# Four banks for the output projection, one block's outputs behind a gate, earlier first loads, another order between the layers

## The chip, the cores and the metric

One Trainium2 chip, eight cores, all running the same program on their own part of the tokens; no core talks to another. The metric is the device time of the slowest core in microseconds. Three executions of the kernel before took 2097.74, 2097.83 and 2098.78 us.

## The reference

Two layers over x (2, 8192, 1024) in float32. Cut to what matters here:

```python
for l in range(2):
    h = rms_norm(x, norm1[l])
    z = h @ w_in[l]                 # pool | q | k | v | sgu u | sgu v | three gates
    y_a = pool_mixer(x_pool, ...) @ w_proj_a[l]
    q, k = rope(rms_norm(q)), rope(rms_norm(k))
    y_b = swa_attention(q, k, v, sinks[l]) @ w_proj_b[l]      # blocks of 128, band of two
    y_c = spatial_gating(u_s, v_s, ...) @ w_proj_c[l]         # chunks of 128
    g = sigmoid(gates)
    merged = g[0] * y_a + g[1] * y_b + g[2] * y_c
    x = x + merged @ w_out[l]
    h = rms_norm(x, norm2[l])
    up = causal_dwconv(h @ w_up[l], conv_w[l], conv_b[l])     # width 3
    gate, val = split(up)
    x = x + (silu(gate) * val) @ w_down[l]
```

## The kernel before

Each core owns 2048 tokens and computes a halo of 384 in front of them. Features lie on the partitions, tokens on the free axis. Every layer has two stages. The mixer stage runs over NMT = 6 tiles of up to 384 tokens (tile 0 is short, 260 columns in layer 0 and 258 in layer 1). The FFN stage runs over NFT = 5 tiles of about 449 tokens.

Every engine has its own instruction list, written out by hand, and the engines meet only at semaphores. Within a mixer tile the output features are worked off in eight chunks c = 0 to 7 of 128. For each chunk TensorE computes three gates (`gate`, banks 0 and 1) and three branch projections (`branch`, banks 6 and 7), ScalarE takes the tanh of the gates, VectorE multiplies and adds into `merged`. Between them stand the steps of the next tile's blocks of 128 tokens, at most three, started at c = 0, 2 and 4. For the block started at c: `tm` (its projections with Wsx, Wq and Wkv, banks 2 and 3 in turn, the ring T) at c, `tr` and `qk` (transposes and scores, banks 4 and 5 in turn, the ring S) at c + 1, `pv` at c + 2 and `fin` at c + 4. `fin` transposes the attention output and computes the pooled channels into one S bank, and the spatial gating into the other; ScalarE copies the first (`attnT`, then `diffT`), VectorE reads the second (`sgt`). `pv` always takes both S banks, 4 and 5. At c = 6 and 7 the sums of squares of the norm of the tile after the next go into a T bank.

After the eight chunks comes the output projection, `wout`, eight times: 8 matmuls into bank 6 or 7, then VectorE multiplies by 0.5 and adds into `xr`. VectorE does four chunks of the norm ahead of the first add, and one more behind each of the first four adds. The small pool map `wp` of the next tile stands behind projection 2. `take(b)` makes TensorE wait until the last reader of bank b is done.

At the start of the program three pieces of x are loaded by SP's queue: `xnp` (the halo's first 256 tokens, norm `n_pre(0)`), `xr` (tile 0, `n_mix(0, 0)`) and `xw1` (tile 1). The second waits until Wkv has landed, the third until Wq has. POOL's queue issues Wsx, Wkv, Wq (`load_tm`), masks, Wu and eight Wgp; ahead of the first it waits until six of the eight chunks of `xnp` have landed. ScalarE's queue loads the small constants (`posi`, `invf`, `vecs`, `rows`), all on one semaphore, which VectorE awaits ahead of the preparation of the angles for sine and cosine.

Between the layers, the last five steps of layer 0's FFN (`down` 2 to 7: 22 matmuls each, an add on VectorE, a store) are interleaved with the first blocks of layer 1: `tm` of blocks 0 to 3, scores, `pv`, `fin`, and the norm `n_mix(1, 1)`. ScalarE's first `fin` of layer 1 waits until the stores of `down` 5 and 6 have landed.

Of the kernel before, what the change touches and what calls it, by code (L numbers as in the profile page):

```python
# [42 lines left out]
PRE = (4, 2)  # L43

DBANK = (6, 7, 0, 1, 6, 7, 6, 7)
J0 = (0, 19)
NJOB = (19, 18)
Q0 = (0, 18)
# [52 lines left out]
def n_mix(l, tau):  # L101
    return 12 * l + 1 - l + tau
# [6 lines left out]
class Mem:  # L109


    def __init__(self, nc, st):
# [3 lines left out]
        def sem(name):  # L116
            return st.enter_context(nc.semaphore(name))
# [138 lines left out]


        self.d_cp = sem("d_consts_pool")
        self.d_cs = sem("d_consts_first")
        self.d_cr = sem("d_consts_rows")  # L260
        self.d_ab = sem("d_consts_layer")
# [78 lines left out]
def tensor_program(nc, m):  # L340
# [138 lines left out]
    def gate(l, tau, c, n):  # L479
        T, w = NMT * l + tau, tile_cols(l, tau)  # L480
        G = 24 * T + 3 * c + n
        b = G % 2
        take(b)
        if n == 0:
            t.wait_ge(m.d_gp[c], 16 * (l + 1))
        for kc in range(8):
            i = t.matmul(ps[:, b, 0:w], lhsT=m.Wgp[c][:, n * 8 + kc, :], rhs=m.hM[tau % 2][:, kc, 0:w], start=(kc == 0), stop=(kc == 7))  # L487
        i.then_inc(m.t_g, 1)
        held[b] = (m.a_g, G + 1)
# [18 lines left out]

    def wout(l, tau, c):
        T, w = NMT * l + tau, tile_cols(l, tau)  # L510
        b = 6 + (32 * T + 24 + c) % 2
        take(b)
        if c == 0:
            t.wait_ge(m.v_g, 40 * T + 40)
        t.wait_ge(m.d_out[c], 16 * (l + 1))
        for kc in range(8):
            i = t.matmul(ps[:, b, 0:w], lhsT=m.Wout[c][:, kc, :], rhs=m.merged[:, kc, 0:w], start=(kc == 0), stop=(kc == 7))  # L517
        i.then_inc(m.t_wo, 1)
        held[b] = (m.v_wo, 8 * T + c + 1)
# [56 lines left out]
    for l in range(2):  # L576
        for tau in range(NMT):
            nxt = tile_jobs(l, tau + 1) if tau + 1 < NMT else []
            start = {2 * k: o for k, o in enumerate(nxt)}
            for c in range(9):  # L580
                j0, j1, j2, j4 = (start.get(c - k) for k in (0, 1, 2, 4))
                if c >= 8:

                    if j4 is not None:
                        fin(l, j4)
                    continue
                if c == 1 and nxt:
                    u(l, tau + 1)
                if c % 2 == 0:
                    if j0 is not None:  # L590
                        tm(l, j0, 0, 2)
                    if j4 is not None:
                        fin(l, j4)
                    if j0 is not None:
                        tm(l, j0, 2, 3)
                    gate(l, tau, c, 0)
                    if j2 is not None:
                        pv(l, j2)
                    gate(l, tau, c, 1)
                    branch(l, tau, c, 0)  # L600
                    gate(l, tau, c, 2)
                    branch(l, tau, c, 1)
                    branch(l, tau, c, 2)
                else:
                    gate(l, tau, c, 0)
                    gate(l, tau, c, 1)
                    if j1 is not None:
                        tr(l, j1)
                    gate(l, tau, c, 2)
                    if j1 is not None:  # L610
                        qk(l, j1, 0)
                    branch(l, tau, c, 0)
                    branch(l, tau, c, 1)
                    branch(l, tau, c, 2)
                    if j1 is not None:
                        qk(l, j1, 1)
                if tau + 2 <= NMT and c >= 6:
                    norm(n_mix(l, tau + 2), 4 * (c - 6), 4 * (c - 5), nextT() if c == 6 else None)
            for c in range(8):
                wout(l, tau, c)  # L620
                if nxt and c == 2:
                    wp(l, tau + 1)
        for f in range(NFT):
            for j in range(NJ):
                up(l, f, j)
                if 13 <= j < 21 and (f + 1 < NFT or l == 0):
                    norm(n_ffn(l, f + 1) if f + 1 < NFT else n_pre(1), j - 13, j - 12, 5)
            for c in range(2):
                down(l, f, c, 0, 19)
            for c in range(2):  # L630
                down(l, f, c, 19, NJ)
            if f + 1 < NFT or l == 1:
                for c in range(2, 8):
                    down(l, f, c, 0, NJ)
            else:

                tm(1, 0, 0, 3)
                tm(1, 1, 0, 3)
                down(l, f, 2, 0, NJ)
                tr(1, 0)  # L640
                tm(1, 2, 0, 3)
                tr(1, 1)
                qk(1, 1, 0)
                down(l, f, 3, 0, NJ)
                qk(1, 1, 1)
                tm(1, 3, 0, 3)
                tr(1, 2)
                down(l, f, 4, 0, NJ)
                pv(1, 1)
                qk(1, 2, 0)  # L650
                qk(1, 2, 1)
                u(1, 0)
                tr(1, 3)
                down(l, f, 5, 0, NJ)
                pv(1, 2)
                qk(1, 3, 0)
                qk(1, 3, 1)
                norm(n_mix(1, 1), 0, 8, nextT())
                down(l, f, 6, 0, NJ)
                down(l, f, 7, 0, NJ)  # L660
                fin(1, 1)
                pv(1, 3)
                fin(1, 2)
                fin(1, 3)
                wp(1, 0)


def scalar_program(nc, m):
# [125 lines left out]
        a.wait_ge(m.v_cv, 4 * v + 3)  # L794
        a.activation(out=m.acc[:, v % 3, 0, 0:w], in_=m.acc[:, v % 3, 0, 0:w], func=AF.Silu).then_inc(m.a_sl, 1)  # L795

    a.dma_start(out=m.posi[:], in_=m.posw_d).then_inc(m.d_cs, 16)
    a.dma_start(out=m.invf[:], in_=m.invf_d).then_inc(m.d_cs, 16)
    for l in range(2):
        a.dma_start(out=m.vecs[:, l], in_=m.vecs_d[l]).then_inc(m.d_cs, 16)  # L800
        a.dma_start(out=m.rows[:, l], in_=m.rows_d[l]).then_inc(m.d_cs, 16)
    a.wait_ge(m.v_ini, 1)
    squares(n_pre(0), 0, 8)
    rsqrt(n_pre(0))

    a.wait_ge(m.v_ini, 2)
    for k in range(2):
        a.activation(out=m.esink[:, k, :], in_=m.esink[:, k, :], func=AF.Exp).then_inc(m.a_ini, 1)
    a.wait_ge(m.v_ini, 12)
# [35 lines left out]
    for l in range(2):  # L845
# [55 lines left out]
        if l == 0:  # L901
            for o in range(2):
                tm(1, o)
                tm_kv(1, o)
                tm_v(1, o)
            tr(1, 0)
            tm(1, 2)
            tr(1, 1)
            tm_kv(1, 2)
            tm_v(1, 2)  # L910
            exp(1, 1, 0)
            tm(1, 3)
            exp(1, 1, 1)
            tr(1, 2)
            tm_kv(1, 3)
            tm_v(1, 3)
            exp(1, 2, 0)
            u(1, 0)
            exp(1, 2, 1)
            tr(1, 3)  # L920
            exp(1, 3, 0)
            exp(1, 3, 1)

            squares(n_mix(1, 1), 0, 8)
            rsqrt(n_mix(1, 1))
            for k in (1, 2):
                a.wait_ge(m.d_fs[k], 16 * ((8 * NFT - 1 - k) // 3 + 1))
            fin(1, 1)
            fin(1, 2)
            fin(1, 3)  # L930
            wp(1, 0)


def vector_program(nc, m):
# [6 lines left out]
    v.memset(m.ones[:], 1.0)  # L941
    v.memset(m.cst[:, 0:1], -0.5)
    v.memset(m.cst[:, 1:2], EPS).then_inc(m.v_ini, 1)
    v.wait_ge(m.d_cs, 16 * 6)
    v.tensor_copy(out=m.posf[:], in_=m.posi[:]).then_inc(m.v_ini, 1)
    ang, tk, rr, r2 = (b4(m.trig[:, k, :], NBLK) for k in range(4))
    v.wait_ge(m.v_ini, 2)
# [190 lines left out]
    def wout(l, tau, c):  # L1138
        T, w = NMT * l + tau, tile_cols(l, tau)
        v.wait_ge(m.t_wo, 8 * T + c + 1)  # L1140
        v.wait_ge(m.d_xr[c], 16 * (T + 1))
        v.scalar_tensor_tensor(out=m.xr[:, c, 0:w], in0=ps[:, 6 + (32 * T + 24 + c) % 2, 0:w], scalar=0.5, in1=m.xr[:, c, 0:w],  # L1142
                               op0=ALU.mult, op1=ALU.add).then_inc(m.v_wo, 1)

    def tap(l, f, j, gv, k):
# [29 lines left out]
            v.tensor_scalar(out=x[:, 0:130], in0=x[:, 0:130], scalar1=m.hv, scalar2=None, op0=ALU.mult).then_inc(m.v_hv, 1)  # L1175

    ones_column()
    norm(n_pre(0), 0, 8)
    v.wait_ge(m.a_ini, 4)
    first_keys(0)  # L1180
# [39 lines left out]
    for l in range(2):  # L1220
# [51 lines left out]
        for f in range(NFT):  # L1272
# [16 lines left out]
            v.memset(m.hM[1][:, :, 0:126], 0.0)  # L1289
            norm_first()  # L1290
            ones_column()
            down(l, f, 0)
            down(l, f, 1)
            first_keys(1)
            block_in(1, 1)
            normed(1, 1)
            normed_v(1, 1)
            down(l, f, 2)
            block_in(1, 2)
            normed(1, 2)  # L1300
            normed_v(1, 2)
            mask(1, 1, 0)
            down(l, f, 3)
            mask(1, 1, 1)
            causal_sgu(1)
            block_in(1, 3)
            pv(1, 1)
            normed(1, 3)
            normed_v(1, 3)
            down(l, f, 4)  # L1310
            mask(1, 2, 0)
            mask(1, 2, 1)
            down(l, f, 5)
# [1 line left out]
            mask(1, 3, 0)  # L1315
            mask(1, 3, 1)
            down(l, f, 6)
            down(l, f, 7)

            v.wait_ge(m.t_tm, 3 * (J0[1] + 2))  # L1320
            norm(n_mix(1, 1), 0, 8)
            fin(1, 1)
            pv(1, 3)
            fin(1, 2)
            fin(1, 3)


def gpsimd_program(nc, m):
# [30 lines left out]
    def load_dn(l, c):  # L1359
# [3 lines left out]
    p.wait_ge(m.p_ini, 1)  # L1363
    p.affine_select(out=m.ident[:], in_=m.ident[:], pattern=[[-1, 128]], compare_op=ALU.not_equal, fill=1.0, base=0,
                    channel_multiplier=1).then_inc(m.p_ini, 1)

    for c in range(6):
        p.wait_ge(m.d_xn[n_pre(0) % 3][c], 16)
    load_tm(0)
    p.dma_start(out=m.maskc[:], in_=m.maskc_d).then_inc(m.d_cp, 16)  # L1370
    p.dma_start(out=m.maskp[:], in_=m.maskp_d).then_inc(m.d_cp, 16)
# [69 lines left out]
def sync_program(nc, m):  # L1441
# [19 lines left out]
        y.dma_start(out=m.xf[:, r % 3, 0:w], in_=m.xin[l][1][c, :, t0:t0 + w]).then_inc(m.d_fr[r % 3], 16)  # L1461

    load_xn(n_pre(0), m.xw_d, -384, 256)

    y.wait_ge(m.d_kv, 16)
    load_xn(n_mix(0, 0), m.xw_d, tile_start(0, 0), tile_cols(0, 0))
    y.wait_ge(m.d_q, 16)
    load_xn(n_mix(0, 1), m.xw_d, tile_start(0, 1), tile_cols(0, 1))
    for l in range(2):
# [178 lines left out]
```

## Time and profile before

| | |
|---|---|
| median of 3 executions | 2097.83 us |
| the profiled execution | 2101.37 us |
| its span, slowest of 8 cores | 2100.3 us (2092.1 to 2100.3) |
| TensorE busy | 1921.6 us, 91% |
| VectorE busy | 1394.7 us, 66% |
| ScalarE busy | 993.0 us, 47% |
| POOL busy | 168.1 us, 8% |
| chain that ended last | PE 75%, DVE 9%, issue 7%, ACT 5%, DMA 2% |

PE is TensorE, DVE VectorE, ACT ScalarE. The chain is followed back from the last instruction to what released each step; the share of an engine in it is the time in which that engine's work set the end.

### The profile page before, as it was taken

Reading aid. Unit: us, or ns where it says so; the run is one execution under the profiler, and the core shown is the slowest. Engines: PE = TensorE matmul, PEld = TensorE weight load, DVE = VectorE, ACT = ScalarE, POOL = GpSimd, SP = SyncE. Lnnn points to the kernel's source line nnn. Section 1 sums busy time; section 2 is a strip of 40 time slices with the busy share of each in tenths; the row PEclk is TensorE's granted clock in tenths of the full one; section 3 lists DMA queues with packets and bytes.
Section 4 is the critical chain, followed back from the end, with each engine's and each line's share of the span. In section 5 each row is a group of like instructions: output and inputs, shape, how many; then the busy total and the mean of one; then the engine's idle time right before and its main releaser. Section 6 shows DMA issues by size and latency. Waiting matters only on the chain.

```text
span 2100.3 us, 38161 instructions; the slowest of 8 cores (2092.1 to 2100.3 us)
## 1 busy us (share of the span) xinstructions
PE 1921.6 (91%) x11829; PEld 1072.8 (51%) x11829; DVE 1394.7 (66%) x2657; ACT 993.0 (47%) x1829; POOL 168.1 (8%) x154
## 2 busy tenths in 40 slices
PE   3688999999999999999996889989998999999999
PEld 1355555554555555555543455545556655555555
DVE  3565666656577868585883566566665859596775
ACT  3544544545344536363643445454442636364452
POOL 3120000101210000000111000000012100000000
PEclk9699999999999999999998899999999999999999
DMA  9932111121996111111676120111248950303111
GB/s 161 160 61 82 31 61 57 35 91 32 196 184 124 63 49 58 54 54 53 127 137 134 34 81 31 61 35 57 81 82 161 191 138 2 99 6 94 35 32 54
DMA packets 110529, 172.13 MB, mean 82 GB/s; under 512 B 11264, under 2 KB 81152, under 8 KB 110336
## 3 DMA queue, kind: packets, MB, share of 16 engines
q0 software_dynamic: 31856, 63.41, 18.7%
q1 hardware_dynamic: 77616, 105.86, 16.4%
q8 instruction: 103, 1.69, 0.3%
q14 instruction: 90, 0.74, 0.1%
q10 hardware_dynamic: 864, 0.43, 0.1%
HBM read 198.43 MB, written 34.64 MB: 111 GB/s over the span
## 4 chain that ended last, share of the span: by engine, by line
PE 75%; DVE 9%; issue 7%; ACT 5%; DMA 2%; DVEq 0%; SPq 0%; ACTq 0%; POOL 0%; POOLq 0%
PE ps L530 29%; PE ps L542 15%; PE ps L487 10%; PE ps L392 8%; PE ps L517 5%; PE ps L505 2%; PE ps L368 2%; ACT ex L743 2%; PE ps L465 1%; DVE th L1122 1%; PE ps L414 1%; DVE hM L983 1%; DMA xr<-xw 1%; PE ps L427 1%; DVE ro L1052 1%
## 5 line engine op out<-in xcount | busy, mean ns | idle before, releaser
L530 PE MATMUL ps<-hF,Wup 128*128 128x451 bf16 (+3 forms) x3520 | 650.3, 343 | 0.0
L1154 DVE SCALAR_TENSOR_TENSOR acc<-ps,vecs_s,acc 128x449 f32<-128x449 f32 (+3 forms) x880 | 531.3, 651 | 47.3 <-ACT acc L788 42.9
L788 ACT ACTIVATE acc<-ps,vecs_s 128x449 f32<-128x449 f32 (+3 forms) x440 | 308.5, 703 | 452.4 <-PE ps L530 447.4
L530 PEld LDWEIGHTS ps<-hF,Wup 128*128 128x128 bf16 x3520 | 343.1, 97 | 293.7
L487 PE MATMUL ps<-hM,Wgp 128*128 128x384 bf16 (+3 forms) x2304 | 381.7, 315 | 7.1 <-ACT th L778 7.1
L542 PE MATMUL ps<-gT,Wdn 128*128 128x449 bf16 (+3 forms) x1760 | 321.4, 344 | 0.0
L487 PEld LDWEIGHTS ps<-hM,Wgp 128*128 128x128 bf16 x2304 | 219.8, 98 | 131.2 <-issue 17.0
L542 PEld LDWEIGHTS ps<-gT,Wdn 128*128 128x128 bf16 x1760 | 171.9, 98 | 146.8 <-issue 3.1
L1122 DVE SCALAR_TENSOR_TENSOR th<-th,ps 128x384 f32<-128x384 f32 (+3 forms) x288 | 149.3, 518 | 141.1 <-PE ps L505 107.1
L778 ACT ACTIVATE th<-ps 128x384 f32<-128x384 f32 (+3 forms) x288 | 131.9, 464 | 198.2 <-PE ps L487 188.0
L1172 DVE TENSOR_TENSOR xf<-ps,xf 128x449 f32<-128x449 f32 (+3 forms) x80 | 46.9, 596 | 178.0 <-PE ps L542 156.9
L1336 POOL TENSOR_TENSOR sm<-sm,cst 128x14 f32<-128x14 f32 (+1 forms) x37 | 91.8, 2481 | 787.1 <-DVE sm L1038 776.1
L517 PE MATMUL ps<-merged,Wout 128*128 128x384 bf16 (+3 forms) x768 | 125.4, 321 | 26.8 <-DVE xr L1142 20.2
L1164 DVE TENSOR_TENSOR gT<-acc 128x449 bf16<-128x449 f32 (+3 forms) x220 | 130.1, 591 | 7.5 <-ACT acc L795 6.1
L795 ACT ACTIVATE acc<-acc 128x449 f32<-128x449 f32 (+3 forms) x220 | 120.0, 546 | 9.8 <-DVE acc L1154 9.8
L517 PEld LDWEIGHTS ps<-merged,Wout 128*128 128x128 bf16 x768 | 75.1, 100 | 73.7 <-issue 34.2
L1031 DVE TENSOR_REDUCE sm<-sqr 128x10 f32<-128x640 f32 x35 | 28.7, 820 | 100.3 <-ACT sqr L712 100.3
L1142 DVE SCALAR_TENSOR_TENSOR xr<-ps,xr 128x384 f32<-128x384 f32 (+3 forms) x96 | 50.3, 524 | 48.3 <-PE ps L517 48.2
L743 ACT ACTIVATE ex<-ps 128x512 bf16<-128x512 f32 x140 | 76.8, 605 | 11.5 <-PE ps L414 10.5
L414 PE MATMUL ps<-qT,kT 64*128 64x512 bf16 x140 | 44.0, 396 | 38.8 <-ACT ex L743 23.1
L392 PE MATMUL ps<-Wq,hM 128*128 128x512 bf16 x280 | 71.3, 401 | 2.8 <-DMA Wq<-wq 2.3
L505 PE MATMUL ps<-attnT,Wgp 128*128 128x384 bf16 (+3 forms) x384 | 73.0, 313 | 0.0
(139 smaller groups left out, 1703.2 us busy)
## 6 DMA issues: line engine op xcount, KB each, us to landing
Wup<-wup POOLq DMA_DIRECT2D x44, 512.0 KB, 25.4
Wgp<-wgp POOLq DMA_DIRECT2D x16, 1024.0 KB, 24.7
x<-xr SPq DMA_DIRECT2D x72, 192.0 KB, 2.0
Wdn<-wdn POOLq DMA_DIRECT2D x16, 704.0 KB, 21.7
xr<-xw SPq DMA_DIRECT2D x40, 192.0 KB, 3.8
xna<-x SPq DMA_DIRECT2D x40, 192.0 KB, 3.9
xr<-x SPq DMA_DIRECT2D x40, 192.0 KB, 3.7
xn<-x SPq DMA_DIRECT2D x32, 225.5 KB, 4.2
```

The lines of the kernel that those rows point to most:

```text
L392: i = t.matmul(ps[:, b, 0:w], lhsT=h[:, kc, tb:tb + 128], rhs=W[:, kc, 0:w], start=(kc == 0), stop=(kc == 7))
L487: i = t.matmul(ps[:, b, 0:w], lhsT=m.Wgp[c][:, n * 8 + kc, :], rhs=m.hM[tau % 2][:, kc, 0:w], start=(kc == 0), stop=(kc == 7))
L517: i = t.matmul(ps[:, b, 0:w], lhsT=m.Wout[c][:, kc, :], rhs=m.merged[:, kc, 0:w], start=(kc == 0), stop=(kc == 7))
L530: i = t.matmul(ps[:, b, 0:w], lhsT=m.Wup[j][:, gv, kc, :], rhs=m.hF[:, kc, 0:w], start=(kc == 0), stop=(kc == 7))
L542: i = t.matmul(ps[:, b, 0:w], lhsT=m.Wdn[c][:, j, :], rhs=m.gT[:, j, 0:w], start=(j == 0), stop=(j == NJ - 1))
L743: a.activation(out=m.ex[:, 2 * kb + grp, :], in_=ps[:, m.b_qk[Q][2 * kb + grp], :], func=AF.Exp, scale=0.125).then_inc(m.a_qk, 1)
L778: a.activation(out=m.th[G % 5][:, 0:w], in_=ps[:, G % 2, 0:w], func=AF.Tanh, scale=0.5).then_inc(m.a_g, 1)
L788: a.activation(out=m.acc[:, v % 3, gv, 0:w], in_=ps[:, (2 * v + gv) % 5, 2:2 + w], func=AF.Identity, scale=m.vecs[:, l, 62 + ch * 3 + 2:62 ...
L795: a.activation(out=m.acc[:, v % 3, 0, 0:w], in_=m.acc[:, v % 3, 0, 0:w], func=AF.Silu).then_inc(m.a_sl, 1)
L1122: v.scalar_tensor_tensor(out=th, in0=th, scalar=1.0, in1=ps[:, 6 + (32 * T + 3 * c + n) % 2, 0:w], op0=ALU.add, op1=ALU.mult).then_inc(m.v ...
L1154: v.scalar_tensor_tensor(out=acc, in0=ps[:, (2 * q + gv) % 5, k:k + w], scalar=m.vecs[:, l, 62 + ch * 3 + k:62 + ch * 3 + k + 1], in1=acc, ...
L1164: v.tensor_tensor(out=m.gT[:, j, 0:w], in0=m.acc[:, q % 3, 0, 0:w], in1=m.acc[:, q % 3, 1, 0:w], op=ALU.mult).then_inc(m.v_mu, 1)
```

## The change

The output projection goes around banks 6, 7, 2, 3 (`OBANK`). At c = 6, where no new block starts, `fin` stands behind the chunk's first gate on TensorE; the lists of the other engines are as before there. At the start POOL no longer waits for x, SP issues `xr` without waiting for Wkv, and the constants for the angles have a semaphore of their own. Between the layers the lists of TensorE, ScalarE and VectorE are in another order. The number of matmuls, elementwise instructions and bytes is the same.

```diff
+OBANK = (6, 7, 2, 3)
...
     def wout(l, tau, c):
-        b = 6 + (32 * T + 24 + c) % 2
+        b = OBANK[c % 4]
         take(b)
...
                 if c % 2 == 0:
                     if j0 is not None:
                         tm(l, j0, 0, 2)
-                    if j4 is not None:
+                    if j4 is not None and j0 is not None:
                         fin(l, j4)
                     if j0 is not None:
                         tm(l, j0, 2, 3)
                     gate(l, tau, c, 0)
+                    if j4 is not None and j0 is None:
+                        fin(l, j4)
                     if j2 is not None:
                         pv(l, j2)
...
                 tr(1, 2)
-                down(l, f, 4, 0, NJ)
                 pv(1, 1)
+                down(l, f, 4, 0, 11)
                 qk(1, 2, 0)
+                u(1, 0)
+                down(l, f, 4, 11, NJ)
                 qk(1, 2, 1)
-                u(1, 0)
+                down(l, f, 5, 0, 11)
                 tr(1, 3)
-                down(l, f, 5, 0, NJ)
+                down(l, f, 5, 11, NJ)
                 pv(1, 2)
+                down(l, f, 6, 0, 11)
                 qk(1, 3, 0)
+                down(l, f, 6, 11, NJ)
                 qk(1, 3, 1)
                 norm(n_mix(1, 1), 0, 8, nextT())
-                down(l, f, 6, 0, NJ)
                 down(l, f, 7, 0, NJ)
...
@@ scalar_program
             exp(1, 3, 0)
+            squares(n_mix(1, 1), 0, 8)
             exp(1, 3, 1)
-            squares(n_mix(1, 1), 0, 8)
             rsqrt(n_mix(1, 1))
...
@@ vector_program
+            first_keys(1)
+            sums_qk(1, 1)
             down(l, f, 0)
             down(l, f, 1)
-            first_keys(1)
-            block_in(1, 1)
...
-            block_in(1, 3)
+            sums_qk(1, 3)
             pv(1, 1)
+            sums_v(1, 3)
+            scale_qk(1, 3)
+            rope_mul(1, 3)
+            rope_add(1, 3)
+            down(l, f, 4)
             normed(1, 3)
             normed_v(1, 3)
-            down(l, f, 4)
...
             down(l, f, 6)
-            down(l, f, 7)
             v.wait_ge(m.t_tm, 3 * (J0[1] + 2))
             norm(n_mix(1, 1), 0, 8)
             fin(1, 1)
             pv(1, 3)
             fin(1, 2)
+            down(l, f, 7)
             fin(1, 3)
...
@@ gpsimd_program
-    for c in range(6):
-        p.wait_ge(m.d_xn[n_pre(0) % 3][c], 16)
     load_tm(0)
...
@@ sync_program
     load_xn(n_pre(0), m.xw_d, -384, 256)
-    y.wait_ge(m.d_kv, 16)
     load_xn(n_mix(0, 0), m.xw_d, tile_start(0, 0), tile_cols(0, 0))
     y.wait_ge(m.d_q, 16)
```

The order on TensorE between the layers, from the transposes of block 2 on; `Wdn_90` to `Wdn_93` are `down` 4 to 7, L427 is `pv`, L414 the scores, L465 `u`, L403 `tr`, L368 the norm sums. Before:

```order
L403 MATMUL ps<-ident,qkn 128x128 x5
L542 MATMUL ps<-gT,Wdn_90 128x449 x22
L427 MATMUL ps<-Vaug,ex 128x65 x16
L414 MATMUL ps<-qT,kT 128x512 x4
L465 MATMUL ps<-hM_125,Wu 128x258 x16
L403 MATMUL ps<-ident,qkn 128x128 x5
L542 MATMUL ps<-gT,Wdn_91 128x449 x22
L427 MATMUL ps<-Vaug,ex 128x65 x16
L414 MATMUL ps<-qT,kT 128x512 x4
L368 MATMUL ps<-msq,ones 128x384 x8
```

And now (the line numbers are three higher):

```order
L406 MATMUL ps<-ident,qkn 128x128 x5
L430 MATMUL ps<-Vaug,ex 128x65 x16
L545 MATMUL ps<-gT,Wdn_90 128x449 x11
L417 MATMUL ps<-qT,kT 128x512 x2
L468 MATMUL ps<-hM_125,Wu 128x258 x16
L545 MATMUL ps<-gT,Wdn_90 128x449 x11
L417 MATMUL ps<-qT,kT 128x512 x2
L545 MATMUL ps<-gT,Wdn_91 128x449 x11
L406 MATMUL ps<-ident,qkn 128x128 x5
L545 MATMUL ps<-gT,Wdn_91 128x449 x11
```

`pv` of block 1 moved ahead of `down` 4, and `down` 4 and 5 are cut into halves that stand between the scores, `u` and the transposes; `down` 6 likewise further on.

The order on TensorE at c = 6 of tile 1, from the last instructions of `fin` on; L452 is the end of `fin`, L487 a gate, L427 `pv`, L505 a branch. Before:

```order
L452 MATMUL ps<-wsT_s,vgb 64x128 x4
L487 MATMUL ps<-hM_128,Wgp_53 128x384 x8
L427 MATMUL ps<-Vaug,ex 128x65 x16
L487 MATMUL ps<-hM_128,Wgp_53 128x384 x8
L505 MATMUL ps<-aT,Wgp_53 128x384 x2
```

And now:

```order
L455 MATMUL ps<-wsT_s,vgb 64x128 x4
L430 MATMUL ps<-Vaug,ex 128x65 x16
L490 MATMUL ps<-hM_128,Wgp_53 128x384 x8
L508 MATMUL ps<-aT,Wgp_53 128x384 x2
L490 MATMUL ps<-hM_128,Wgp_53 128x384 x8
```

The gate that stood between `fin` and `pv` now stands ahead of `fin`, behind the scores; `fin` and `pv` follow each other directly.

## Rows read from the trace of the kernel before

**Rows 1.** The list of cores, core by core

```profile
core 0: 2100.3 us, clock 0.976
...
core 2: 2097.0 us, clock 0.976
```

**Rows 2.** The page's costliest groups, the output projection on TensorE

```profile
L517 PE MATMUL ps<-merged,Wout 128*128 128x384 bf16 (+3 forms) x768 | 125.4, 321 | 26.8 <-DVE xr L1142 20.2
```

**Rows 3.** Timeline, output projection of tile 1, TensorE, then VectorE: start, length, instruction

```profile
264.19 2.76 PE L517 MATMUL ps<-merged,Wout 128*128 128x384 bf16 x16 [0.17 <-issue]
268.93 1.46 PE L517 MATMUL ps<-merged,Wout 128*128 128x384 bf16 x8 [1.98 <-DVE xr L1142]
...
270.55 6.87 PE L517 MATMUL ps<-merged,Wout 128*128 128x384 bf16 x40
277.25 1.04 PE L392 MATMUL ps<-Wsx,hM 128*128 128x256 bf16 x8
...
266.00 2.21 DVE L983 SCALAR_TENSOR_TENSOR hM<-xna,vecs_s,rs 128x384 bf16<-128x384 f32 x4 [0.79 <-ACT rs L688]
268.12 0.55 DVE L1142 SCALAR_TENSOR_TENSOR xr<-ps,xr 128x384 f32<-128x384 f32 x1
```

**Rows 4.** Timeline, the same step of tile 0, TensorE and VectorE

```profile
176.60 1.95 PE L517 MATMUL ps<-merged,Wout 128*128 128x260 bf16 x16
...
180.74 0.42 DVE L1142 SCALAR_TENSOR_TENSOR xr<-ps,xr 128x260 f32<-128x260 f32 x1
...
189.21 1.04 PE L392 MATMUL ps<-Wsx,hM 128*128 128x256 bf16 x8
```

**Rows 5.** Timeline, c = 6 of tile 1

```profile
247.88 0.38 PE L439 MATMUL ps<-ident,attn_tm 128*128 128x128 bf16 x4 [0.61 <-ACT ex L743]
...
249.22 0.38 ACT L753 ACTIVATE diffT<-ps 128x256 bf16<-128x256 f32 x1
249.65 0.42 DVE L1110 TENSOR_TENSOR sgt<-ps,brep_s 128x256 f32<-128x256 f32 x1
...
250.22 0.64 PE L427 MATMUL ps<-Vaug,ex 128*128 128x65 bf16 x16
```

**Rows 6.** DMA queues from 36 to 40 us: packets, MB, share of the engines

```profile
q0 software_dynamic: 288, 0.45, 75.8%
q1 hardware_dynamic: 285, 0.27, 26.6%
```

**Rows 7.** The start: chain of core 0, its timeline, last the timeline of core 7

```profile
3.39 6.17 DMA xnp<-xw
...
10.18 0.84 POOL L1345 DMA_DIRECT2D Wsx<-wsx  x1 [8.42 <-DMA xnp<-xw]
...
17.53 5.96 POOL L1351 DMA_DIRECT2D Wgp<-wgp  x8
...
35.47 2.01 PE L392 MATMUL ps<-Wkv,hM 128*128 128x512 bf16 x8
...
51.49 3.29 DVE L983 SCALAR_TENSOR_TENSOR hM<-xr,vecs_s,rs 128x260 bf16<-128x260 f32 x8 [6.52 <-ACT rs L688]
...
33.02 1.89 PE L392 MATMUL ps<-Wkv,hM 128*128 128x512 bf16 x8
...
44.48 1.69 DVE L983 SCALAR_TENSOR_TENSOR hM<-xr,vecs_s,rs 128x260 bf16<-128x260 f32 x4 [2.08 <-ACT rs L688]
```

**Rows 8.** Between the layers: TensorE's stretch, timeline, waits, ScalarE's timeline

```profile
1105.32:1149.22 43.90, 30.50 (x161) 0.81 0.55 129
...
1105.32 4.39 PE L542 MATMUL ps<-gT,Wdn 128*128 128x449 bf16 x22
...
PE ps L414 <- DVE attn_tm L1101: 6.3, 2, 4.6
PE ps L427 <- DVE sgt L1110: 3.2, 1, 3.2
...
1151.00 0.18 ACT L751 ACTIVATE attnT<-ps 128x8 bf16<-128x8 bf16 x1 [9.57 <-DMA x<-xf]
```

## What the change does to the time, predicted

> **What bounds the kernel now.** I read, in this order: the list of cores, the page's groups, then the timelines of the four places that the diff touches, and the chain of waits last. The slowest core spans 2100.3 us and the next one 2097.0 [rows 1]; the profiled execution took 2101.37, 3.5 more than the median 2097.83. TensorE is busy nearly everywhere. What this change can reach is TensorE's idle time in three places: ahead of the output projection (26.8 us over 12 tiles, 20.2 of it put down to VectorE's `xr` step [rows 2]), between the layers, and at the start. So every gain is a wait removed on TensorE, none is work removed. The two FFN stages (about half of the span) are not touched.
>
> **Part 1, four banks for the projection.** In a full tile the first two projections run at 264.19; the third starts at 268.93 after 1.98 us idle, because bank 6 is free only when VectorE has added projection 0, and VectorE first does four norm chunks (266.00, 2.21 us) and starts that add at 268.12 [rows 3]. Eight projections and the small pool map take 264.19 to 277.25, 13.06 us; the last five run in some 6.5, so one is 1.30, and the pool map is 0.32 (1.30 after 268.93 it is 270.23, and 270.55 comes next). Without a wait: 8 x 1.30 + 0.33 = 10.7. Now projections 2 and 3 go to banks 2 and 3, whose holders (block projections and the norm sums, read by ScalarE just ahead of VectorE's norm at 266.00) are done. Projection 4 wants bank 6 at 264.19 + 4 x 1.30 + 0.33 = 269.7; VectorE has freed it by 268.9. Projections 5 to 7 come 1.30 apart, VectorE's pairs of norm chunk and add 0.6 + 0.5 = 1.1 apart, so they don't wait. Gain 2.14: the 1.98 and 0.16 of start-up. The same gap stands in all eight full tiles with a next tile, 1.98 us in five, 1.61, 1.93 and 0.75 in three of layer 1: 14.2 + 8 x 0.16 = 15.5 us. In tile 0 of a layer, 260 columns, the step takes 176.60 to 189.21 = 12.6 us [rows 4]. A new wait arises there: one projection is only 0.89, VectorE's pair 0.86, and VectorE's first add starts late (180.74), so projection 4 waits 0.6 and the next tile's block projection, which takes bank 2, waits 0.85 for the add of projection 6. I step that to 185.8: 3.4 less, of which about half is a stretch at the lower clock behind the idle time. I take 2.9 for each of two: 5.8. **Part 1: -21.3.** What is queued behind the new wait on banks 2 and 3 is each next tile's first block projection; in a full tile the add of projection 7 (0.55) ends just as the 0.88 us of the first 8 matmuls do, so nothing is charged. Bounds: -23 if tile 0 keeps all of 3.4, -15 if the next tile's projection waits 0.6 ten times.
>
> **Part 2, `fin` behind the first gate of c = 6.** Now `fin` starts at 247.88 after 0.61 idle (its bank waits for an exponential), and the gate (1.30) hides that wait, nine times (5.5 us). But the next step, `pv`, takes the same two banks, which are free once ScalarE has copied `attnT` and `diffT` (end 249.22 + 0.38) and VectorE has done `sgt` (end 250.07). Until now the gate covered these; `pv` ran at 250.22 [rows 5]. In the new order the gate runs 247.27 to 248.57, `fin` from 248.57, ScalarE's `diffT` ends 1.72 after its start (249.60 - 247.88), 250.29, and `pv` goes at 250.43: 0.2 later than now. The wait changes its place and grows: nine times 0.2, **+1.9**. Bounds: -5.5 (all of the 0.61 is gained) to +4 (0.4 each). ScalarE's tanh of that gate now stands behind `fin` in its queue and comes at about 250.4, where it was (250.38).
>
> **Part 3, the start.** POOL issues Wsx at 1.8 us instead of 10.18 [rows 7]; its queue moves on by 8.4 us. SP issues the second x load (xr) right behind the first (xnp). The price is that xnp, alone with the constants until now and landed by 9.6 [rows 7], shares the DMA engines. When both queues have work they move packet for packet, 288 and 285 in 4 us, about 70 per us each [rows 6]. xnp is 1024 packets (8 chunks of 128 partitions); with the constants on ScalarE's queue as a third I estimate 55 to 60 per us, so it lands at 18 to 20. Norm, first keys and Wsx/Wkv/Wq of block 1 then reach Wq at about 29 to 30, with Wq long there; xr's 1024 packets follow by 35 to 38. Core 0 had Wkv start at 35.47 and the norm of tile 0 wait until 51.49, since xr landed late; core 7 went from 33.02 to 44.48 in a chain of steps with x there [rows 7]. So core 0 goes to about 33 + 11.5 = 44.5 to 45.5, some 6 to 7 us less, but the others gain hardly anything, and the span is the slowest core's. Cores within 3 us of it [rows 1] take over: **-4** on the profiled execution, -2 against the median. Bounds: -9 (xnp hardly delayed) to +4 (xnp lands at 26, behind Wkv). The blocks of tile 0 after that are a chain of small steps, moved as a whole. The third x load still waits for Wq, which now comes sooner too.
> VectorE's sine preparation overlaps the weight issues now as before: Wsx took 0.84 us to issue beside it, eight Wgp without it 5.96, so 0.75 each [rows 7]; overlap costs 0.1 an issue.
> By the Trainium skill (SBUF — State Buffer, section SBUF: two separate sides), POOL can't write the descriptors of its transfers while VectorE runs an instruction in a two-port mode, and the transfer waits for them. Against the 0.1 us of the rows, that rule would have the weights wait for VectorE's preparation instruction by instruction, in all some 3 us; it is a rival below.
>
> **Part 4, between the layers.** From 1105.32 to 1149.22 TensorE is busy 30.50 of 43.90 us at a mean clock of 0.81 [rows 8]. so 13.4 idle. `down` 4 comes before `pv` of block 1, then scores, u and transposes in a row, each waiting for ScalarE or VectorE, 6.3 of it in two waits for `attn_tm`, the longest 4.6. The new order puts half a `down` (4.39 / 2 = 2.2 us) between each of these and its releaser, and VectorE divides block 1's output before the rope of block 3. Stepping through: transposes end 1105.4, `pv` waits for mask and copy to 1106.6 (1.2 new), half `down`, scores at 1109.3 (division done 1108.7), u waits 0.6 for VectorE's scale at 1110.4, then halves and small steps with no wait, norm sums at 1125.0 as ScalarE's squares now come before the last exponential, `down` 7 to 1131.7, `fin` to 1132.6. Idle saved: 13.4 - 1.8 = 11.6. The clock: 30.50 x 0.81 = 24.7, so 5.8 us are the lower level's; the drops lie in and behind the waits; I take 5 of it back (bounds 0 and 5.8). Then the norm (8 chunks on VectorE) runs beside `down` 7, so `pv` of block 3 no longer waits 3.2 us for `sgt` [rows 8]; what is late next is ScalarE's `fin`, which waits until the store of `down` 6 has landed (a store held it until 1151.00 [rows 8]): 2 us saved, not 3.2. **Part 4: -18.5**; bounds -13 (clock stays low) to -21. `down` 7's add moves behind `fin` of block 2, its store to about 1141, and ScalarE's first step of layer 1 waits for that store, at about 1145 at the earliest by the rest: covered by 1 to 2 us. The adds of `down` 0 and 1 come 8 us later; their banks are not wanted until `down` 4.
>
> **The sum.** -21.3 + 1.9 - 4 - 18.5 = -41.9: 2101.4 becomes 2059.5. Against the median, with -2 for the start: 2097.8 - 39.9 = **2058 us**. I take this one, because what the profile has over the median is mostly core 0's late x. A measurement of this kernel can tell about 0.2% (4 us) from no change.
>
> **The rivals.**
> - *x starves a little*: xnp lands at 26, all cores lose 4 where they gained 2: 2064. For: three queues share from 4 us on. Against: the packets alternate. 0.15.
> - *The layers' order saves half*: ScalarE's table loads become the chain, and its clock stays low: -10, 2066.5. For: in the new order ScalarE still changes its function between exponentials and gelu. 0.12.
> - *`fin` gains its 0.61*: -5.5 instead of +1.9: 2050.6. Against: `pv` needs the very banks that `fin` holds. 0.09.
> - *POOL's descriptors wait for VectorE*: weights 3 us later: 2061. 0.03.
> - *Slower*: x's queue is served only when the weights' queue is empty. POOL queues 11 MB (Wsx, Wkv, Wq, Wu, eight Wgp in bf16) without a gap; at 0.45 MB in 4 us [rows 6] they take 98 us, so xnp would land some 88 later than now: +88 - 41.9 + 4 = +50, 2148. It decides from the point where xnp is over 46 us later than now. Against: the two queues' equal packets. 0.02.
>
> **How the numbers follow.** The forecast has 0.59, its own range 2053 to 2063. The range of 8 in 10 takes in the first three rivals: **2049 to 2069**. Faster by over 0.2%: 0.97; within: 0.01; slower: 0.02.
>
> **What would show it.** Projection: no idle time of over 0.3 us ahead of the third projection in a full tile, 10.7 to 10.9 from the first to the next tile's block projection, and 0.5 to 0.9 waited by tile 1's first block projection. c = 6: no wait ahead of `fin`, but 0.8 to 1.1 ahead of `pv`, put down to `diffT`. Start: xnp's last chunk lands at 18 to 20, norm of tile 0 on core 0 at 44 to 46. Layers: from the tail of `down` 1 to layer 1's first block projection 19 us less, `down` 5 and 6 in halves with no wait over 1 us. Wrong if the median is above 2069 or if `pv` at c = 6 starts earlier than now.

## The result, and the profile after

The changed kernel takes 2053.57 us (median of four executions, 2052.41 to 2054.68) where the kernel before takes 2098.31 (2097.74 to 2100.30, the three executions shown above and one more). The ratio is 0.978, 95% interval 0.9768 to 0.9792: 44.7 us less. In a later job on another chip it was 0.9775 (0.9761 to 0.979). The forecast was 2058, in a range of 2049 to 2069. Some executions of every kernel fall into a slower state, in which the cores of one die or of both show a lower granted clock; medians and ratios below leave these out.

The profiled execution took 2052.41 us. The list of its cores:

```profile
core 0: 2050.3 us, clock 0.983
core 1: 2051.4 us, clock 0.984
...
core 6: 2051.1 us, clock 0.982
```

Two things differ from [rows 1]: the spans are shorter, and the mean granted clock is higher on every core, 0.982 to 0.986 against 0.973 to 0.976. The page's groups of the output projection and of the scores:

```profile
L520 PE MATMUL ps<-merged,Wout 128*128 128x384 bf16 (+3 forms) x768 | 118.6, 313 | 7.3 <-DVE merged L1144 5.7
L417 PE MATMUL ps<-qT,kT 64*128 64x512 bf16 x140 | 42.6, 389 | 29.5 <-ACT ex L752 20.0
```

The first answers to [rows 2]: 26.8 us of idle time became 7.3, and VectorE's `xr` step is no longer its main releaser. The second is the largest idle time that is left on TensorE.

**The projection**, timeline of tile 1 (answers to [rows 3]) and of tile 0 (answers to [rows 4]):

```profile
168.88 2.83 PE L520 MATMUL ps<-merged,Wout 128*128 128x260 bf16 x24
...
173.70 3.71 PE L520 MATMUL ps<-merged,Wout 128*128 128x260 bf16 x32 [0.50 <-DVE xr L1150]
177.72 1.03 PE L395 MATMUL ps<-Wsx,hM 128*128 128x256 bf16 x8 [0.32 <-DVE xr L1150]
...
252.69 4.06 PE L520 MATMUL ps<-merged,Wout 128*128 128x384 bf16 x24
256.58 0.49 PE L479 MATMUL ps<-diffT,wpbd_s 128*128 128x384 bf16 x2
256.91 6.66 PE L520 MATMUL ps<-merged,Wout 128*128 128x384 bf16 x40
263.41 0.82 PE L395 MATMUL ps<-Wsx,hM 128*128 128x256 bf16 x6
```

Tile 1: no wait, 252.69 to 263.41 is 10.72 us (forecast 10.7). Tile 0: 168.88 to 177.72 is 8.84, 3.8 less than before (stepped as 3.4 less, charged as 2.9), with the two waits that the forecast named, 0.50 and 0.32 (forecast 0.6 and 0.85).

**c = 6 of tile 1** (answers to [rows 5]):

```profile
234.91 0.86 PE L417 MATMUL ps<-qT,kT 64*128 64x512 bf16 x2 [0.40 <-ACT ex L752]
235.71 1.47 PE L490 MATMUL ps<-hM,Wgp 128*128 128x384 bf16 x8
237.02 0.39 PE L442 MATMUL ps<-ident,attn_tm 128*128 128x128 bf16 x4
...
238.71 0.64 PE L430 MATMUL ps<-Vaug,ex 128*128 128x65 bf16 x16 [0.85 <-DVE sgt L1118]
239.19 1.46 PE L490 MATMUL ps<-hM,Wgp 128*128 128x384 bf16 x8
```

The wait of 0.61 ahead of `fin` has become one of 0.85 ahead of `pv`. From the scores' second half to the second gate it is 4.28 us (239.19 - 234.91), as before.

**The start**, from the chain of waits, the timelines and the DMA queues of the first 40 us on core 0 (answers to [rows 6, 7]):

```profile
5.30 15.64 DMA xnp<-xw
```

```profile
1.99 0.84 POOL L1366 DMA_DIRECT2D Wsx<-wsx  x1 [0.24 <-issue]
...
33.96 1.89 PE L395 MATMUL ps<-Wkv,hM 128*128 128x512 bf16 x8
...
45.24 3.29 DVE L991 SCALAR_TENSOR_TENSOR hM<-xr,vecs_s,rs 128x260 bf16<-128x260 f32 x8 [1.92 <-ACT rs L697]
...
q0 software_dynamic: 2731, 4.01, 66.3%
q1 hardware_dynamic: 2717, 2.69, 28.1%
```

The last chunk of `xnp` lands at 5.30 + 15.64 = 20.9 (forecast 18 to 20), and the norm of tile 0 begins at 45.24 (forecast 44 to 46). In all the two queues moved 2731 and 2717 packets, but x's queue was empty for part of the time, so that total alone says little. Here are the same two queues from 15 to 20 us, when both had work:

```profile
q0 software_dynamic: 345, 0.68, 83.2%
q1 hardware_dynamic: 346, 0.32, 26.3%
```

That is one packet for one, as the forecast assumed from [rows 6]. The Trainium skill (DMA: Bandwidth & Descriptors, section Queues, rings and completion order) states that an engine goes around its queues packet by packet; this trace agrees.

**Between the layers**, TensorE and ScalarE on core 0, then the DMA queues from 1107.8 to 1115.7 (answers to [rows 8]):

```profile
1105.99 4.39 PE L545 MATMUL ps<-gT,Wdn 128*128 128x449 bf16 x22
1110.22 0.39 PE L442 MATMUL ps<-ident,attn_tm 128*128 128x128 bf16 x4
...
1116.01 1.04 PE L430 MATMUL ps<-Vaug,ex 128*128 128x65 bf16 x16 [4.94 <-ACT diffT L762]
...
1107.88 0.32 SPq L1535 DMA_DIRECT2D x<-xf  x1
...
1115.62 0.18 ACT L760 ACTIVATE attnT<-ps 128x8 bf16<-128x8 bf16 x1 [8.06 <-DMA x<-xf]
...
q0 software_dynamic: 664, 1.21, 99.8%
q1 hardware_dynamic: 144, 0.23, 9.0%
...
x<-xf SPq DMA_DIRECT2D x1, 224.5 KB, 7.6
```

The whole, from the end of block 2's transposes to tile 0's first block projection, as a window of TensorE (columns as in the first row of [rows 8]: length, busy time, granted clock, DMA share, GB/s):

```profile
1083.74:1123.92 40.18, 29.18 (x226) 0.89 0.88 181
```

The same work was 56.92 us long before (1105.32 to 1162.24). Up to `fin` the new order does what was stepped: from 1083.74 to `fin` at 1110.22 it is 26.5 us, against 43.9 for the same work [rows 8], 17.4 less (forecast 11.6 + 5 = 16.6). Behind `fin` stands a wait that was not forecast at this size: `pv` of block 3 waits 4.94 us for ScalarE (4.6 to 5.5 over the eight cores), which waits for the store of `down` 6. Its 144 packets needed 7.6 us to land, with 664 packets of weights (the last Wgp and Wout) in the other queue.

### The profile page after: what moved, and what is told of

Same layout as the page of the kernel before. It is cut to its first block, busy times and chain, and to the rows that moved or that the text cites. A ratio compares the mean times of both kernels' runs of the same rounds, so it can differ in the third digit from the quotient of the medians.

```text
span 2051.4 us, 38159 instructions; the slowest of 8 cores (2047.1 to 2051.4 us)
## 1 busy us (share of the span) xinstructions
PE 1903.3 (93%) x11829; PEld 1066.0 (52%) x11829; DVE 1391.5 (68%) x2657; ACT 992.1 (48%) x1829; POOL 168.2 (8%) x154
## 4 chain that ended last, share of the span: by engine, by line
PE 77%; DVE 10%; issue 7%; ACT 4%; DMA 1%; DVEq 0%; SPq 0%; ACTq 0%
PE ps L533 30%; PE ps L545 15%; PE ps L490 10%; PE ps L395 8%; PE ps L520 5%; PE ps L508 2%; PE ps L371 2%; ACT ex L752 2%; DVE th L1130 1%; PE ps L468 1%; PE ps L417 1%; PE ps L430 1%; DVE ro L1060 1%; DVE hM L991 1%; ACT L723 1%
## 5 line engine op out<-in xcount | busy, mean ns | idle before, releaser
L490 PEld LDWEIGHTS ps<-hM,Wgp 128*128 128x128 bf16 x2304 | 218.7, 98 | 130.7 <-issue 15.8
L520 PE MATMUL ps<-merged,Wout 128*128 128x384 bf16 (+3 forms) x768 | 118.6, 313 | 7.3 <-DVE merged L1144 5.7
L395 PE MATMUL ps<-Wkv,hM 128*128 128x512 bf16 (+1 forms) x296 | 69.4, 378 | 0.0
```

Of the source, the lines that this page charges most:

```text
L395: i = t.matmul(ps[:, b, 0:w], lhsT=h[:, kc, tb:tb + 128], rhs=W[:, kc, 0:w], start=(kc == 0), stop=(kc == 7))
```

## The experiments

In the runs below "alone" is a part put into the kernel before. The four single parts ran on one chip in one job (kernel before: 2099.70), the next four on a second chip (2115.36), the last four on a third (2098.71). On the second chip cores 0 to 3 ran at a lower clock than cores 4 to 7 with every kernel: the kernel before took 2109.4 us on the mean of the first four and 2095.2 on the mean of the others, which is what cores 4 to 7 take on the third chip too (2094.7).

**The four parts alone.** `p1_banks` has `OBANK` and its two uses, `p2_fin` only this:

```diff
-                    if j4 is not None:
+                    if j4 is not None and j0 is not None:
                         fin(l, j4)
...
                     gate(l, tau, c, 0)
+                    if j4 is not None and j0 is None:
+                        fin(l, j4)
```

`p3_start` has the change's lines on `d_ct`, `d_cs`, POOL's and SP's waits; `p4_layers` the three lists between the layers.

> The kernel before with the four banks of the output projection alone. Theory A, the waits alone: 21 us under the kernel before (ten projections, 15.5 us in the full tiles and 5.8 in the two short ones), so a ratio of 0.990; the low-clock stretches behind each projection stay as they are. Theory B, waits and clock: the pauses of TensorE inside the projection also bring the granted clock down for some microseconds behind it, so that with the pauses gone most of the low-clock stretches of the mixer stages go as well and the gain is 25 to 29 us (ratio 0.987). Rival: the waits only move to the next tile's first block projection, gain under 10 us.

> The kernel before with the outputs of the third block behind the first gate projection at c=6 alone (eight places). The trace of the changed kernel shows the same time from the scores to the second gate, 4.28 us, on both sides: so 0 (within 1 us). The forecast had +1.9. Rival: -5, the idle time ahead of the outputs is gained and the wait ahead of the next product costs nothing.

> The kernel before with the part at the start alone (own semaphore for the two trigonometry inputs, weights and the first tile's x issued at once). Core 0 reaches its first gate 6 us earlier, the mean of the eight cores 2 us: the slowest core decides, so -1 to -6 us, most likely -2. Rival: the start of all cores ends later since the loads share the queues, +2 or more.

> The kernel before with the other order between the layers alone. From the change's trace on core 0: first up projection of the last stage of layer 0 to tile 0's first block projection of layer 1 is 15.8 us shorter, and the ScalarE copy that waits for a store costs some 3 us of the 18.5 that were forecast. Theory: -15 to -17. Rival, the order alone is worth 18.5 and the store's delay comes from the other parts: -18 to -19.

| | median us | ratio to before | 95% | worked out, us |
|---|---|---|---|---|
| part 1 | 2075.95 | 0.9881 | 0.9864 to 0.9897 | -25.0 |
| part 2 | 2098.76 | 0.9991 | 0.998 to 1.0002 | -1.9 |
| part 3 | 2099.12 | 0.9993 | 0.9983 to 1.0004 | -1.5 |
| part 4 | 2087.37 | 0.9933 | 0.9916 to 0.9949 | -14.1 |

The last column is (ratio - 1) x 2099.7. The sum is -42.5; the plain differences of the medians are smaller and sum to -37.6. The whole change gave 0.978, so -46 on this base. Part 1 came out between its two theories: its interval, 21.6 to 28.6, ends just above theory A's 21, and the medians differ by 23.8. Parts 2 and 3 can't be told from nothing by their intervals. Part 4 came out at or below its theory; its trace has the same wait behind `fin` as the changed kernel (4.7 to 5.5 us over the cores), so the store's delay belongs to this part and not to a neighbour.

To see where part 1's surplus comes from, I took the time from the first projection of a tile to that of the next, for layer 0's five pairs on core 0, from the timelines (us):

```
                tile 0-1   1-2    2-3    3-4    4-5
before            87.6     89.4   87.8   89.5   58.6
part 2 alone      86.1     88.0   87.8   88.1   60.2
part 1 alone      83.8     85.8   85.9   86.1   56.4
changed kernel    83.8     85.9   85.8   86.1   56.4
```

The times come in steps: a pair takes its base, or its base plus 1.4 to 1.7 us. The step is a stretch at the lower of TensorE's two levels, 1.2 GHz in place of 2.4. Over eight cores and two layers there are 80 pairs. Before, 38 of them stand a step above the lowest time of their pair with two banks; with part 2 alone it is 28, with part 1 alone 19 (against the lowest with four), in the changed kernel none. The lowest times alone, summed over the ten pairs, differ by 19 us between two banks and four; that is what the removed waits give, against 21.3 forecast. On the mean of the cores the ten pairs sum to 800.1 us before, 777.6 with part 1 alone and 773.8 in the changed kernel; what these differences have beyond the 19 is the clock.

The record of the granted clock in each trace also tells where the low stretches begin. With part 1 alone all 19 in the pairs begin at `fin` of c = 6, between 0.1 us before its first matmul and 1.1 us behind it, so at the end of its wait of 0.61 us or right behind. With part 2 alone, where `fin` has no wait, all 28 begin at the pauses of the output projection. Before, 21 begin at `fin` of c = 6, and 19 at the projection: 14 of them in tile 0, whose pause is 2.9 us long, 3 in a full tile and 2 ahead of a layer's last tile (two of these 40 hardly lengthen their pair). So each part takes away one of two places where the clock falls, and the other goes on.

**Parts taken out of the changed kernel, and two new edits.** `a_two` is the changed kernel with `OBANK = (6, 7, 6, 7)`, `a_nofin` (run again as `a_nofin2`) has `fin` ahead of the first gate again. `a_pv` moves `pv`:

```diff
-                    if j2 is not None:
+                    if j2 is not None and j0 is not None:
                         pv(l, j2)
                     gate(l, tau, c, 1)
+                    if j2 is not None and j0 is None:
+                        pv(l, j2)
```

`a_loads` holds back the last nine weight loads between the layers:

```diff
-            for c, d in ((4, 0), (5, 2), (6, 3), (7, 5)):
+            for c, d in ((4, 0), (5, 2), (6, 3)):
...
-            for c, d in enumerate((5, 5, 6, 6, 6, 7, 7, 7)):
-                p.wait_ge(m.t_dn, 8 * F + d + 1)
+            p.wait_ge(m.a_fin, 2 * Q0[1] + 1)
+            load_gp(1, 7)
+            for c in range(8):
                 load_out(1, c)
```

> The changed kernel with two banks again in the output projection (part 1 undone, the other three parts kept). Theory A, the waits alone: 21 us slower than the changed kernel, 23 to 24 under the kernel before. Theory B, waits and clock: 25 to 29 slower than the changed kernel, 16 to 20 under the kernel before, and pauses of TensorE behind a projection at the lower clock come back. Rival, the parts help each other: under 15 below the kernel before.

> The changed kernel with the third block's outputs ahead of the gate again (part 2 undone). Theory: the 0.61 us ahead of the outputs come back and the 0.85 us ahead of the next product go, so the same as the changed kernel within 2 us. The forecast's own term would make it 1.9 us faster than the changed kernel; the rival that part 2 gained its 0.61 makes it 5 slower.

> The changed kernel with the value product of c=6 (where no block is projected) behind the second gate projection. If the 0.85 us that TensorE waits there for VectorE's evacuation is on the path, the gate projection of 1.8 us covers it: 6 to 7 us faster than the changed kernel (eight places), ratio to the kernel before 0.975. Rival: VectorE reaches its own operations behind the product later and the wait moves to a branch projection or the fifth gate buffer: no gain, or up to 3 us lost.

> The changed kernel with the last gate-weight load and the eight output-weight loads between the layers held back until ScalarE has taken the first outputs of layer 1 (SWDGE queue empty while the store of down 6 is on its way). Theory: the store that took 7.7 us to land under these loads lands in 5 us or less, TensorE's wait of 4.9 us falls to 2, so 2.5 to 4 us faster than the changed kernel. Rival: the store's landing time does not come from the loads, the wait stays 4.9 and the time is the same.

Ratios to the kernel before: `a_two` 0.9903 (0.989 to 0.9915), `a_nofin` 0.9816 (0.9802 to 0.9831), `a_pv` 0.9754 (0.9742 to 0.9767), `a_loads` 0.9782 (0.9769 to 0.9794). The changed kernel was not in this job. Against its 0.9775 from the third job, part 1 undone costs some 27 us, near theory B; in `a_nofin` moving `fin` back costs some 8 to 9, on the side that only its third case had, and beyond that case's 5. The last job therefore has the changed kernel beside the same edit. `a_pv` gains some 4 us and `a_loads` nothing that the slowest core could tell. Cores 4 to 7, which this chip did not slow, tell more: against the kernel before on the same cores the changed kernel took 45.6 us less (third chip), `a_pv` 54.0, `a_loads` 48.2, `a_nofin` 36.7 and `a_two` 18.9. So `a_pv` is 8 us faster than the changed kernel and `a_loads` 3, while `fin` moved back costs 9 and two banks 27. In the trace of `a_loads` the mechanism is plain. ScalarE and TensorE on core 0, then the queues while that store was on its way:

```profile
1118.11 0.18 ACT L760 ACTIVATE attnT<-ps 128x8 bf16<-128x8 bf16 x1 [3.49 <-PE ps L447]
...
1118.50 0.40 PE L430 MATMUL ps<-Vaug,ex 128*128 128x65 bf16 x8 [0.38 <-ACT diffT L762]
1119.31 0.40 PE L430 MATMUL ps<-Vaug,ex 128*128 128x65 bf16 x8 [0.41 <-DVE sgt L1118]
...
q1 hardware_dynamic: 144, 0.23, 18.2%
...
x<-xf SPq DMA_DIRECT2D x1, 224.5 KB, 2.0
```

The same 144 packets land in 2.0 us instead of 7.6 when no weights stand beside them; ScalarE no longer waits for them, and TensorE's 4.94 us are 0.8. On this core the stretch from the second half of the norm sums to the pool map shrinks from 19.1 to 14.7 us. Some of these 4.4 us are lost again right behind it, where the projection with Wkv now waits 1.26 us for ScalarE's `xab` (0 to 3.2 on cores 4 to 7).

**Beside the changed kernel on one chip.** `a_best` has both new edits, `a_best_nofin` has them and `fin` ahead of the gate.

> The changed kernel itself, beside the next three on the same chip. Its ratio to the kernel before should be 0.978 again (0.976 to 0.980).

> The same kernel as a_nofin (part 2 undone), now beside the changed kernel on one chip. Theory of the waits alone: TensorE's pause of 0.61 us at c=6 comes back and that of 0.85 us goes, so 0 to 2 us faster than the changed kernel. Theory of the clock: the 0.61 us stands right behind the 0.40 us ahead of the scores and 0.7 and 0.16 before it, and the granted clock falls behind such a row of pauses (in a_nofin core 4 ran the gate projection behind it at 1.2 GHz, 2.60 us for 1.48); with fewer low stretches in the changed kernel, undoing part 2 makes it 5 to 10 us slower.

> The changed kernel with both edits: the value product of c=6 behind the second gate projection, and the late weight loads between the layers held back until ScalarE has taken the first outputs. If both add up as their traces say (eight times 0.85 us, and 3.9 us from the norm sums to tile 0's gates), 10 us faster than the changed kernel, ratio 0.973. Rival: the edit of the loads is lost in the wait for ScalarE's first copy and only 6 us are left.

> As a_best, but the third block's outputs ahead of the first gate projection again. Now the 0.61 us stand against nothing: by the waits alone 5 us slower than a_best (eight places); if the row of pauses brings the clock down as well, 10 to 15 slower.

| | median us | ratio to before | 95% | against the changed kernel |
|---|---|---|---|---|
| changed kernel | 2051.42 | 0.9775 | 0.9761 to 0.979 | |
| `fin` back (`a_nofin2`) | 2064.81 | 0.9836 | 0.9822 to 0.985 | +12.8 |
| both edits (`a_best`) | 2043.46 | 0.9735 | 0.9721 to 0.9749 | -8.4 |
| both edits, `fin` back | 2057.11 | 0.9796 | 0.9781 to 0.9811 | +4.4 |

The last column is the difference of the ratios times 2098.7. With part 1 in place, part 2 is worth some 13 us, and 13 as well on top of the two edits. That is the slowest core's time; the mean of the eight cores goes from 2048.9 to 2057.6, 8.7 more. The waits don't explain this: in `a_nofin2` the pauses at c = 6 are those of the kernel before. Here is that place on core 0 in tiles 1 and 2 of `a_nofin2`:

```profile
240.09 0.38 PE L442 MATMUL ps<-ident,attn_tm 128*128 128x128 bf16 x4 [0.61 <-ACT ex L750]
240.92 1.47 PE L490 MATMUL ps<-hM,Wgp 128*128 128x384 bf16 x8
...
324.47 0.86 PE L417 MATMUL ps<-qT,kT 64*128 64x512 bf16 x2 [0.40 <-ACT ex L750]
325.94 0.38 PE L442 MATMUL ps<-ident,attn_tm 128*128 128x128 bf16 x4 [0.61 <-ACT ex L750]
326.87 2.74 PE L490 MATMUL ps<-hM,Wgp 128*128 128x384 bf16 x8
```

and the same stretch in windows (length, busy time and count of TensorE's matmuls, its weight loads, VectorE, ScalarE and POOL, then the granted clock, DMA share, GB/s):

```profile
322.00:326.00 4.00, 2.72 (x14) 0.94 (x14) 2.79 (x6) 3.56 (x6) 0.00 (x0) 1.00 0.00 0
326.00:330.00 4.00, 4.00 (x35) 2.37 (x36) 2.52 (x5) 1.28 (x4) 0.00 (x0) 0.58 0.76 210
330.00:334.00 4.00, 4.00 (x34) 2.42 (x30) 1.61 (x4) 1.33 (x4) 0.00 (x0) 1.00 0.50 184
```

The same eight gate matmuls take 1.47 us in one tile and 2.74 in the next, behind equal pauses: the clock fell in one and not in the other. In `a_nofin2` 19 of the 80 pairs stand one step up, in `a_best_nofin` 11, and every one of these 30 low stretches begins within 1.5 us behind the start of `fin` at c = 6. In the changed kernel (both traces), `a_loads`, `a_pv` and `a_best` no pair stands a step up. (In `a_pv` and `a_loads` a few are 0.5 to 0.9 us up, on cores 0 to 3 of the second chip alone.) In all of these, `fin` stands behind the gate, so that 1.3 us more of matmuls lie between the pause of 0.40 and the next one. The next one may even be longer: 0.85 in place of 0.61, and in no trace does the clock fall behind it. The pauses ahead of it (0.7 at the transposes, 0.16 at a branch) are there in both orders.

`a_best` is the fastest version, 55 us under the kernel before. Its c = 6 on core 0, with no pause from the first gate to the second branch:

```profile
239.77 1.47 PE L490 MATMUL ps<-hM,Wgp 128*128 128x384 bf16 x8
241.08 0.65 PE L430 MATMUL ps<-Vaug,ex 128*128 128x65 bf16 x16
241.57 0.49 PE L508 MATMUL ps<-aT,Wgp 128*128 128x384 bf16 x2
```

Its pairs in layer 0 are 82.9, 84.9, 85.0, 85.2 and 56.4 us, 0.9 less in each of four, 7.2 over both layers. The gap between the last projection of layer 0 and the first of layer 1 went from 630.9 to 627.1 on the mean of the cores (628.6 to 623.8 at its shortest). Together that is 11.0 of the 11.2 us by which the mean of the cores fell, 2048.9 to 2037.7.

## Why the prediction came out, point by point

The time was forecast 4.4 us too long. Behind that stand one term with the wrong sign, two that were mis-sized, and one that was near what was measured.

- *Part 1, -21.3.* The waits went as stepped: 10.72 us in a full tile, 8.84 in tile 0. Alone it gave -25.0 (interval 21.6 to 28.6). By the pairs it is 22.5 on the mean of the cores (800.1 to 777.6), of which 19 are waits and some 3 the clock. So the term was a little small. It looked for the lower clock behind tile 0's projection, and there most of the projection's falls are; it did not see that the clock also falls at c = 6, in tiles of every length, which part 1 leaves as it is.
- *Part 2, +1.9.* This is the step that failed: "the wait changes its place and grows: nine times 0.2". The place was right, and the size nearly (0.85 was foreseen as 0.8 to 1.1, the net was 0.0 in tile 1; the places are ten and not nine, their waits before 0.61 us in eight and 0.51 in two). The profile puts the wait down to `sgt`, where the forecast said `diffT`; by their rows the two end within 0.2 us of each other. But the sum asked only how long TensorE waits. Where the pause stands was worth 13 us with part 1 in place, against -1.9 (-4.2 to +0.4) alone, where the pauses of the projection still brought the clock down. The rival "`fin` gains its 0.61" has a price near the truth (2050.6), and a mechanism that the trace refutes.
- *Part 3, -2 on the median.* Measured -1.5 (interval -3.6 to +0.8), which can't be told from nothing. On core 0 the first gate comes 6.4 us earlier, on the mean of the others 1.1; `xnp` landed 0.9 us behind its range and the norm of tile 0 within it. The rival "x starves" fell: 20.9, not 26. So did the slower rival: 346 packets of x's queue moved beside 345 of the weights'. For the rival of the descriptors there is only this: POOL's eight Wgp issues, about half of them beside VectorE's preparation now (9.29 to 12.6 us), took 6.00 us, against 5.96 without it before [rows 7], so no wait of POOL shows, and the chain reached 45.24 without 3 us for it. By the Trainium skill (SBUF — State Buffer, section SBUF: two separate sides) it is the writing of the descriptors that VectorE would hold up; when each was written no row shows.
- *Part 4, -18.5.* On core 0 from the transposes to tile 0's first block projection it was 16.7 less (56.92 to 40.18); alone, -14.1 (10.7 to 17.6). From the end of `down` 1 on it was 15.8 less (86.7 to 70.9), against the 19 that the forecast looked for. The step that missed is "2 us saved, not 3.2" behind `fin`: it became 0.7 lost (13.02 us before, 13.70 after). The store of `down` 6 was taken to land in about 5 us, and landed in 7.6. With less idle time ahead of it, it now comes sooner behind the weights: the last Wgp and two Wout were issued 14.6 us ahead of the store before (1131.45 against 1146.02 on core 0), and 9.4 us now (1098.49 against 1107.88), with three more Wout in between. `a_loads` shows that the weights are the cause.
- *The sum.* -39.9 against -44.7. The gain of part 2 that the sum lacks and the delay of the store have opposite signs and partly cancel, so a total within 0.3% of the forecast is in part luck and says little on the terms.

A cross-check of the clock: (1 - clock) x span is the time by which the lower level could have lengthened a core's run, if TensorE was busy in it. Over the executions on all chips but the second, and all cores, its mean is 52 us before, 34 for the changed kernel, 44 for `a_nofin2`, 31 for `a_best`. The span less this is 2042.8, 2015.6, 2013.5 and 2006.7. By this, at most 18 of the change's 45 us are the clock, and part 2 costs 2 us of waits (near its forecast) while it gives up to 11 of clock, 9 net on the mean of the cores. It is an upper bound for the clock, as part of the low stretches is idle time.

What stays open: why the clock falls in one tile and not in the next, with equal pauses. Pauses and place are not all of it: in `a_nofin2` 8 of the 19 are the same pair, the fourth of layer 1, on all eight cores, while three other pairs with the same place have none. The whole change gave 2 to 4 us more than the four ratios summed (8 more than the medians' differences). The raised pairs point to the clock: 38 before, 19 less with part 1 alone, 10 less with part 2 alone, but 38 less with both; yet the intervals of the four sums are as wide as the difference.

## What to carry to other kernels

Count TensorE's pauses not only by length: several short ones in a row can bring its clock down, and here one gate's matmuls between two of them were worth 13 us, though the ten waits of 0.51 to 0.61 ahead of `fin` sum to 5.9 and came back at another place. So if an instruction has to wait anyway, try to place the wait away from the other pauses, and compare tile times for steps of equal size before you call the rest noise. And when a step is moved earlier, list the transfers that are keyed to it: here a small store that others wait for shared the engines with the weights that were issued just before it, and took 7.6 us in place of 2.0.

## What the hardware showed that I had not expected

- The granted clock fell (`a_nofin2`, 0.58 from 326 to 330) in a stretch where TensorE is busy but for pauses of 0.71, 0.16, 0.40 and 0.61 us at c = 5 and 6. The Trainium skill (TensorE: Matmul & The Clock Gate, section A second HAM failure mode: psum-queue depth-cycling) tells of the like, a clock that swings because TensorE idles briefly and often between groups of matmuls; the trace agrees.
- One such stretch costs 1.4 to 1.7 us of a tile, on all cores alike. Cores differ in how many they have, and the slowest of eight counts: in `p4_layers` core 5 spans 2089.7 us at a mean clock of 0.974 and core 6 2075.6 at 0.980.
- A store of 144 packets lands in 2.0 us alone and in 7.6 us beside 664 packets of weights.
